# An mLSTM scan over 18 turns, reordered, with its normalised outputs written by POOL in one product with a broadcast column

### What is the reference?

```python
def step(carry, xs):
    C, n, m = carry
    qt, kt, vt, it, lf = xs
    bcum = jnp.cumsum(lf, axis=1)
    dmat = bcum[:, :, None, :] - bcum[:, None, :, :] + it[:, None, :, :]
    dmat = jnp.where(causal, dmat, -jnp.inf)
    inter = bcum + m[:, None, :]
    m_t = jnp.maximum(inter, jnp.max(dmat, axis=2))
    w_intra = jnp.exp(dmat - m_t[:, :, None, :])
    w_inter = jnp.exp(inter - m_t)
    qk = jnp.einsum('bthd,bshd->btsh', qt, kt) * w_intra
    num = jnp.einsum('btsh,bshe->bthe', qk, vt) + w_inter[..., None] * jnp.einsum('bhed,bthd->bthe', C, qt)
    den = jnp.sum(qk, axis=2) + w_inter * jnp.einsum('bhd,bthd->bth', n, qt)
    hout = num / jnp.maximum(jnp.abs(den), jnp.exp(-m_t))[..., None]
    m_new = m_t[:, -1]
    w_s = jnp.exp(bcum[:, -1:, :] - bcum + it - m_new[:, None, :])
    decay = jnp.exp(bcum[:, -1] + m - m_new)
    C_new = decay[..., None, None] * C + jnp.einsum('bsh,bshe,bshd->bhed', w_s, vt, kt)
    n_new = decay[..., None] * n + jnp.einsum('bsh,bshd->bhd', w_s, kt)
    return (C_new, n_new, m_new), hout
```

### What was edited?

The scan's block is rewritten. The staging copies are gone: every engine reads `gate_cols` and `qT` directly. The row broadcast goes into a PSUM tile with two halves and is issued two turns ahead, as are the argument, the exponentials and the key weights. Lines taken out that the listing above shows are left out of the diff, but for the main ones. ACT multiplies the state's product by the inter weight, in four instructions, where DVE did it in one. The product of numerator and reciprocal, which DVE did, is one POOL instruction with the reciprocal as a broadcast column; it writes `ml_h` directly where the other direction has not written yet, and otherwise writes `ml_h_turn`, which a second POOL instruction adds. `num`, `inter` and `den` have two buffers. The context's state has a buffer of its own, so that the latent state is loaded at the start. The clearing of `ml_h` before the scan is gone.

```diff
--- before.py
+++ after.py
@@ -1975,7 +1975,6 @@
                     for t in range(NT):
                         pool.wait_ge(q_loaded[t % 2], 32 * (t // 2 + 1))
                         pool.tensor_scalar(kk[:, t], kk[:, t], W ** -0.5, None, ALU.mult).then_inc(k_scaled, 1)
-                    pool.memset(hs[:], 0.0)
                 @block.tensor
                 def _(pe):
@@ -2026,194 +2025,208 @@
         state_out, state_in = self.sem("ml_state_out"), self.sem("ml_state_in")
...
+        r_turned, inter_done, num_done, upd_done = (self.sem("ml_" + x) for x in ("r_turned", "inter_done", "num_done", "upd_done"))
+        arg_done, pt_done, summed, own, den_done, state_done = (self.sem("ml_" + x) for x in
+            ("arg_done", "pt_done", "summed", "vector", "den_done", "state_done"))
+        w_done, inter_scaled = self.sem("ml_w_done"), self.sem("ml_inter_scaled")
+        kw_done, decayed, h_done, h_added = (self.sem("ml_" + x) for x in ("k_weighted", "decayed", "h_done", "h_added"))
         with ExitStack() as s2:
...
+            CC = self.sb(s2, "ml_context_state", [P, 2, H, AUG])
             kw = self.sb(s2, "ml_k_weighted", [P, 2, H * W])
             arg = self.sb(s2, "ml_arg", [P, 2, H * P])
             wt = self.sb(s2, "ml_weights", [P, 2, H * P])
             pt = self.sb(s2, "ml_weighted", [P, 2, H * P])
...
+            inter = self.sb(s2, "ml_inter", [P, 2, H, AUG])
+            num = self.sb(s2, "ml_num", [P, 2, H, AUG])
+            hn = self.sb(s2, "ml_h_turn", [P, H, W])
+            den = self.sb(s2, "ml_den", [P, 2, 3, H])
+            rb = self.ps(s2, "ml_r_bank", [P, 2, 512])
             ab = self.ps(s2, "ml_num_banks", [P, 2, 2, 256])
             bb = self.ps(s2, "ml_inter_banks", [P, 2, 2, 256])
             ub = self.ps(s2, "ml_update_banks", [P, 2, 2, 256])
             halves = lambda x: x.rearrange("p (a b) e -> p a b e", a=2)
...
+            TURNS = 2 * NT
+            class Turn:
+                def __init__(self, n):
+                    step = n // 2
+                    self.n, self.d, self.first = n, n % 2, step == 0
+                    self.tile = 0 if step == 0 else (step if self.d == 0 else NT - step)
+                    self.adds = n == 1 or step > NT // 2
+                    self.added = sum(1 for i in range(n) if i == 1 or i // 2 > NT // 2)
+            turns = [Turn(n) for n in range(TURNS)]
             with nc.Block() as block:
                 @block.sync
                 def _(sync):
+                    sync.dma_start(CT[:], self.t["state"]).then_inc(state_in, 16)
                     sync.wait_ge(state_done, 2)
...
+                    sync.dma_start(self.t["new_state"], CC[:]).then_inc(state_out, 16)
                     sync.wait_ge(state_out, 16)
...
                 @block.gpsimd
                 def _(pool):
-                    def stage(n, d, tile, first):
...
-                        pool.tensor_copy(col[:, d], self.gate_cols[:, bass.ds(tile, 1), :, d, :].rearrange("p a q h -> p (a q) h")).then_inc(staged_c, 1)
-                        pool.tensor_copy(qs[:, d], qT[:, bass.ds(tile, 1), :].rearrange("p a x -> p (a x)")).then_inc(staged_q, 1)
...
-                    def decay(n, d):
...
-                    def add(n, d, tile, first):
...
+                    def weight_keys(x):
+                        if not x.first:
+                            pool.wait_ge(upd_done, x.n - 1)
+                        pool.tensor_tensor(kw[:, x.d].rearrange("p (h w) -> p h w", h=H), kk[:, x.tile].rearrange("p (h w) -> p h w", h=H),
+                                           self.gate_cols[:, x.tile, WS, x.d, :, None].broadcast_to([P, H, W]), ALU.mult).then_inc(kw_done, 1)
+                    def decay(x):
+                        pool.wait_ge(inter_done, x.n - 1)
+                        pool.tensor_tensor(CT[:, x.d], CT[:, x.d], self.gate_cols[:, x.tile, DEC, x.d, :, None].broadcast_to([P, H, AUG]),
+                                           ALU.mult).then_inc(decayed, 1)
+                    def output(x):
+                        pool.wait_ge(den_done, x.n + 1)
+                        out = hn[:] if x.adds else hs[:, x.tile]
+                        if x.adds and x.added:
+                            pool.wait_ge(h_added, x.added)
+                        pool.tensor_tensor(out, num[:, x.d, :, 0:W], den[:, x.d, 2, :, None].broadcast_to([P, H, W]), ALU.mult).then_inc(h_done, 1)
+                        if x.adds:
+                            pool.wait_ge(h_done, x.n + 1)
+                            pool.tensor_tensor(hs[:, x.tile], hs[:, x.tile], hn[:], ALU.add).then_inc(h_added, 1)
+                    weight_keys(turns[0])
+                    weight_keys(turns[1])
+                    for x in turns:
+                        if not x.first:
+                            decay(x)
+                        if x.n > 0:
+                            output(turns[x.n - 1])
+                        if x.n + 2 < TURNS:
+                            weight_keys(turns[x.n + 2])
+                    output(turns[TURNS - 1])
                 @block.tensor
                 def _(pe):
...
+                    def broadcast_rows(x):
+                        if not x.first:
+                            pe.wait_ge(arg_done, x.n - 1)
                         for h in range(H):
...
+                            mm = nc.tensor.transpose(rb[:, x.d, h * P:(h + 1) * P],
+                                                     self.gate_cols[:, x.tile, RR, x.d, h:h + 1].to_broadcast([P, P]), self.ident)
                         mm.then_inc(r_turned, 1)
...
+                    broadcast_rows(turns[0])
+                    broadcast_rows(turns[1])
+                    for x in turns:
+                        n, d = x.n, x.d
+                        v = lambda h: vv[:, x.tile, h, :]
+                        if not x.first:
                             pe.wait_ge(state_in, 16)
...
+                            if n >= 4:
+                                pe.wait_ge(state_done, n - 1)
+                                pe.wait_ge(inter_scaled, n - 2)
+                            elif n == 3:
+                                pe.wait_ge(inter_scaled, 1)
                             for h in range(H):
...
+                                mm = nc.tensor.matmul(bb[:, h // 2, h % 2, 0:AUG], qT[:, x.tile, h * P:(h + 1) * P], CT[:, d, h], start=True, stop=True)
                             mm.then_inc(inter_done, 1)
...
                         pe.wait_ge(pt_done, n + 1)
+                        if n > 0:
+                            pe.wait_ge(summed, n)
                         for h in range(H):
                             mm = nc.tensor.matmul(ab[:, h // 2, h % 2, 0:AUG], pt[:, d, h * P:(h + 1) * P], v(h), start=True, stop=True)
                         mm.then_inc(num_done, 1)
...
+                        pe.wait_ge(kw_done, n + 1)
+                        if n > 0:
                             pe.wait_ge(state_done, n)
                         for h in range(H):
                             mm = nc.tensor.matmul(ub[:, h // 2, h % 2, 0:AUG], kw[:, d, h * P:(h + 1) * P], v(h), start=True, stop=True)
                         mm.then_inc(upd_done, 1)
...
+                        if n + 2 < TURNS:
+                            broadcast_rows(turns[n + 2])
                 @block.scalar
                 def _(act):
...
+                    def weights(x):
+                        act.wait_ge(arg_done, x.n + 1)
+                        if not x.first:
+                            act.wait_ge(pt_done, x.n - 1)
                         for h in range(H):
                             cols = slice(h * P, (h + 1) * P)
...
+                            op = nc.scalar.activation(wt[:, x.d, cols], arg[:, x.d, cols], ACT.Exp, bias=self.gate_cols[:, x.tile, A, x.d, h:h + 1])
+                        op.then_inc(w_done, 1)
+                    def scale_inter(x):
+                        act.wait_ge(inter_done, x.n - 1)
+                        if x.n >= 4:
+                            act.wait_ge(summed, x.n - 1)
+                        for h in range(H):
+                            op = nc.scalar.activation(inter[:, x.d, h], bb[:, h // 2, h % 2, 0:AUG], ACT.Copy,
+                                                      scale=self.gate_cols[:, x.tile, WI, x.d, h:h + 1])
+                        op.then_inc(inter_scaled, 1)
+                    weights(turns[0])
+                    weights(turns[1])
+                    for x in turns:
+                        if not x.first:
+                            scale_inter(x)
+                        if x.n + 2 < TURNS:
+                            weights(turns[x.n + 2])
                 @block.vector
                 def _(dve):
...
+                    link = Link(dve, own)
+                    def weight_arg(x):
+                        mask = self.par("mask_fwd" if x.d == 0 else "mask_bwd")
+                        dve.wait_ge(r_turned, x.n + 1)
```

(96 more changed lines are left out.)

10 lines of the change are left out of this document (removed).

### Where does the old version spend its time?

The page is one execution under the profiler, slowest core; times in us unless marked ns, Lnnn a source line. Parts: engine busy times, 40 slices in busy tenths (PEclk is TensorE's granted clock), DMA queues, the critical chain, the costliest instruction groups (busy, mean ns, idle before and its releaser), DMA issues. The chain is left out here.

```text
span 3891.1 us, 51407 instructions
## 1 busy us (share of the span) xinstructions
PE 3370.2 (87%) x17312; PEld 2930.7 (75%) x17312; DVE 2036.8 (52%) x3664; ACT 1111.2 (29%) x2499; POOL 1825.4 (47%) x1704
## 2 busy tenths in 40 slices
PE   5989876467777999999996877888879799999999
PEld 3777735356666999999995665777768699999998
DVE  3789846677734233333334677888872333333333
ACT  4111121356622111011012116888860401101100
POOL 0631114445530544554552546888850255446445
PEclk9999987679988999999998887999999899999999
DMA  5168740210020111011001212000011111110111
GB/s 189 55 243 297 273 139 12 84 28 15 11 92 11 55 55 43 32 54 42 34 33 49 90 66 50 17 16 16 13 47 46 60 38 43 49 38 32 54 43 49
DMA packets 137945, 254.02 MB, mean 65 GB/s; under 512 B 65400, under 2 KB 81048, under 8 KB 133824
## 3 DMA queue, kind: packets, MB, share of 16 engines
q1 hardware_dynamic: 137744, 252.39, 19.0%
q10 hardware_dynamic: 80, 0.08, 0.0%
HBM read 208.30 MB, written 44.91 MB: 65 GB/s over the span
## 5 line engine op out<-in xcount | busy, mean ns | idle before, releaser
L836 POOL TENSOR_TENSOR x<-x,ff_gated 128x512 f32<-128x512 f32 x396 | 513.2, 1297 | 319.0 <-DVE ff_gated L921 296.7
L830 POOL TENSOR_TENSOR ff_lo<-ff_raw,ff_hi 128x1024 fp32r<-128x1024 f32 x132 | 329.0, 2500 | 547.1 <-ACT ff_hi L797 547.1
L921 DVE TENSOR_TENSOR ff_gated<-ff_y_banks,gate_tokens 128x512 f32<-128x512 f32 x396 | 274.0, 692 | 412.4 <-PE ff_y_banks L895 412.4
L630 PE MATMUL tile_sum<-w_hi,tokens_hi 128*128 128x512 f32 x1008 | 404.8, 402 | 76.8 <-DVE w_lo L661 45.3
L797 ACT ACTIVATE ff_hi<-ff_raw 128x1024 fp32r<-128x1024 f32 x132 | 137.9, 1060 | 1118.7 <-PE ff_y_banks L895 720.5
L910 DVE TENSOR_TENSOR ff_silu<-ff_silu,ff_up_banks 128x384 f32<-128x384 f32 x132 | 72.6, 550 | 718.2 <-PE ff_up_banks L866 718.2
L631 PE MATMUL tile_sum<-w_lo,tokens_hi 128*128 128x512 f32 x1008 | 401.9, 399 | 0.0
L632 PE MATMUL tile_sum<-w_hi,tokens_lo 128*128 128x512 f32 x1008 | 401.0, 398 | 0.0
L862 PE MATMUL ff_gate_banks<-tokens_hi,ff_hi 128*128 128x384 f32 x1056 | 354.5, 336 | 19.4 <-POOL ff_lo L830 19.4
L863 PE MATMUL ff_gate_banks<-tokens_lo,ff_hi 128*128 128x384 f32 x1056 | 354.0, 335 | 0.0
L863 PE MATMUL ff_up_banks<-tokens_lo,ff_hi 128*128 128x384 f32 x1056 | 353.2, 334 | 0.0
(11 more groups left out here) (257 smaller groups left out, 7472.2 us busy)
## 6 DMA issues: line engine op xcount, KB each, us to landing
ff_raw<-in_w_ffn SPq DMA_DIRECT2D x132, 512.0 KB, 3.2
mod_unit<-in_w_mod SPq DMA_DIRECT2D x80, 512.0 KB, 5.6
scratch_mixer_in<-tile_out SPq DMA_DIRECT2D x90, 256.0 KB, 3.2
w_raw<-in_w_in_even SPq DMA_DIRECT2D x14, 1024.0 KB, 8.8
scratch_mod_acc<-qk_work SPq DMA_DIRECT2D x20, 512.0 KB, 6.6
mod_acc_back<-scratch_mod_acc SPq DMA_DIRECT2D x20, 512.0 KB, 4.8
q_double<-scratch_mixer_in SPq DMA_DIRECT2D x72, 128.0 KB, 2.5
mod_raw<-in_w_mod SPq DMA_DIRECT2D x8, 1024.0 KB, 6.4
```

The costliest lines, as they stand in the source:

```text
L630: nc.tensor.matmul(acc, self.hi[k // 4][:, k % 4, mine], w_hi, start=(k == 0), stop=False)
L830: pool.tensor_tensor(lo[:, u], raw[:, slot], hi[:, u].bitcast(F32), ALU.subtract).then_inc(lo_done, 1)
L836: pool.tensor_tensor(self.x[:, t, cols], self.x[:, t, cols], y[:, m % YB], ALU.add).then_inc(added, 1)
```

### What were the times without the change?

| | whole program | scan, 611 to 720 us |
|---|---|---|
| length, us | 3891.1 | 109.0 |
| PE busy, us | 3370.2 | 69.56 |
| DVE busy, us | 2036.8 | 76.34 |
| ACT busy, us | 1111.2 | 17.89 |
| POOL busy, us | 1825.4 | 58.78 |
| granted TensorE clock | 0.939 | 0.83 |

### What happened to the run time?

The edit saved 1.1% of the run time.

The kernel with the change took 3845.89 us (median of four, 3843.97 to 3846.97) against 3886.26 us before on the same chip (3884.76 to 3890.84): a ratio of 0.9894, 95% interval 0.9881 to 0.9906. That is 40 us or 1.1% less. The forecast was 3851 us, in a range of 3840 to 3865.

What follows compares the result with a forecast made beforehand. It took the mLSTM scan's serial turns as the bound, no engine being full. Fifteen spacings save 26 us, the state load 9, first turns 1 to 2, POOL's tail costs about 1: about 36 together, giving 3851 us, range 3840 to 3865.

Steps and rivals of the forecast that it cites:

- a DVE series with two waits: Old scan turn: DVE holds its end, waiting 1.2 us for broadcast rows and 1.34 us for ACT's four exponentials.
- The term that was too large: New scan turn: its links come to 5.3 us, so fifteen spacings save 15 x 1.7 = 26 us.
- The scaling: ACT's four new scalings in each turn, standing behind the exponentials: estimated at 1.3 us.
- the denominator: Denominator link of the new scan turn, between final sum and state update: 0.60 us.
- the update: State update link of the new scan turn, between denominator and argument: 0.65 us.
- priced the product: Normalised product in each scan turn: the change takes it from DVE, 0.69 us.
- strongest way to fail: Scan: POOL's outputs and DVE's SBUF operations slow each other, TensorE's clock falls; turn 7.5 us, time about 3888 us.
- POOL's share: POOL in a new turn: three products and, in half the turns, an add; 4.4 us, under 5.3.
- The state load: Between last context and first latent turn: 15.2 us, 8.3 PE idle for the load; 5.3 to 6 remain, saving 9.
- the forecast of slack: TensorE in the scan: it has slack at the clock it had.
- The cleared accumulator: Clearing ahead of the scan: it ended before the block did, so removing it saves nothing.

### Why was the prediction right?

**The main cause.** The scan is a series of turns, and the change shortened each turn from 7.02 to 4.93 us on the mean. Fifteen spacings give 31.4 of the 41.1 us that the scan lost; the step from context to latent chunks gives 9.0, the first turns 1.9, and POOL's longer tail takes 1.3 back. The whole program moved from 3886.26 to 3845.89 us. The turn is shorter because two 0.69 us products left DVE and because POOL's work, and the broadcast behind it, left the series.

**What the old turn was made of.** The prediction read it as a DVE series with two waits, 1.2 us for the broadcast rows and 1.34 us for the exponentials. The trace before shows another link. Timeline of three turns (start us, us, engine, line [idle before, what ended it]):

```profile
621.24 0.20 POOL L2079 COPY ml_cols<-gate_cols 128x24 f32<-128x24 f32 x1 [3.28 <-DVE ml_h_turn L2204]
...
623.95 1.27 POOL L2099 TENSOR_TENSOR ml_h<-ml_h,ml_h_turn 128x512 f32<-128x512 f32 x1
624.68 1.09 DVE L2181 TENSOR_TENSOR ml_weighted<-ml_weights,ml_scores 128x512 f32<-128x512 f32 x1 [1.34 <-ACT ml_weights L2160]
...
637.38 0.69 DVE L2175 SCALAR_TENSOR_TENSOR ml_arg<-ml_r_bank,params 128x512 f32<-128x512 f32 x1 [1.07 <-PE ml_r_bank L2122]
638.49 1.27 POOL L2099 TENSOR_TENSOR ml_h<-ml_h,ml_h_turn 128x512 f32<-128x512 f32 x1
639.41 0.89 DVE L2181 TENSOR_TENSOR ml_weighted<-ml_weights,ml_scores 128x512 f32<-128x512 f32 x1 [1.34 <-ACT ml_weights L2160]
...
643.98 0.69 DVE L2175 SCALAR_TENSOR_TENSOR ml_arg<-ml_r_bank,params 128x512 f32<-128x512 f32 x1 [0.41 <-PE ml_r_bank L2122]
645.75 1.26 POOL L2099 TENSOR_TENSOR ml_h<-ml_h,ml_h_turn 128x512 f32<-128x512 f32 x1
646.02 1.54 DVE L2181 TENSOR_TENSOR ml_weighted<-ml_weights,ml_scores 128x512 f32<-128x512 f32 x1 [1.34 <-ACT ml_weights L2160]
```

In all 14 turns in which the two met, the weighted scores ended 0.54 to 0.56 us behind the end of POOL's add, whether they had started early and taken 1.54 us or late and taken 0.86. The wait for the rows ranged from 0.41 to 1.10 us there, and the turn stayed at 7.26 to 7.28. So that wait lay in slack, and the series from one sum to the next ran through POOL. In us: sum 0.73, denominator 0.61, product and hand-over to POOL 0.76, POOL's copies, key weights and decay 2.71, its add 1.27, what was left of the scores 0.47, product by the inter weight 0.72, together 7.27 us. This is read from the trace; no run changed the old kernel in one of these links. Once POOL's work was out of the series the rows did count: with the staged rows put back in the changed kernel the turn took 5.43 us. It did not harm the forecast, because the saving was taken as the measured old spacing less a sum for the new turn. The 1.2 us were also too much: 9.2 of the 22.0 us behind them belong to the one turn behind the state load, and the 14 steady turns waited 0.76 us on the mean.

**What each part is worth, put back alone in the changed kernel.** The scan is 95.8 us in the changed kernel.

| put back | spacing, us | scan, us | longer by |
|---|---|---|---|
| nothing | 4.93 | 95.8 | |
| normalised product on DVE | 6.29 | 115.5 | 19.7 |
| the same, decay kept apart from it | 5.62 | 104.9 | 9.1 |
| product by the inter weight on DVE | 5.58 | 106.7 | 10.9 |
| broadcast rows from a staged copy | 5.43 | 106.5 | 10.7 |
| state load behind the store | 5.03 | 101.8 | 6.0 |

With the product kept apart from the decay the four add up to 36.7 of 41.1 us. The other 4.4 us were not isolated, and the prices are not bare ones, since each holds what the shifted instructions lose or gain beside POOL's. In the old order POOL's copies, key weights and decay also waited for the product itself, so parts were tied together in a way that no single run puts back.

**The term that was too large: the turn.** The prediction made it 5.3 us; it is 4.96 in the first eight spacings and 4.93 on the mean of all fifteen. Its order of links was right: sum, denominator, update, argument, exponentials, ACT's scaling. The scaling was put at 1.3 us from the four exponentials and the link took 1.12; the denominator 0.49 and not 0.60, the update 0.59 and not 0.65. Together that is the distance to 4.96. The fifteen spacings saved 31.4 us where 26 were forecast, which is the distance from 3851 to 3846. That the scaling and not the weighted scores ends this link holds in the first eight spacings, but barely: with POOL's key weights held back until the scores were done, the scores fell from 1.00 to 0.69 us, the turn stayed at 4.96 us, and DVE waited 0.42 us for ACT. In every second turn of the other half the scores, blocked by POOL's add, took 1.31 us and themselves set the sum's start.

**What it got right for too simple a reason.** It priced the product at its 0.69 us of duration in the old trace. That is the price in a DVE that has SBUF to itself. In the new schedule the product would have run beside POOL's decay of the state and taken 1.48 us: put back alone it cost 19.7 us, and with the decay moved out of its way 9.1. Giving it to POOL was therefore worth about twice its duration, and the 0.69 us of the old trace came from a POOL that was waiting for this product. The prediction named contention between the two engines as its strongest way to fail; it is there, but most of it fell on slack. In the first eight spacings the weighted scores' 0.31 us of it hides under ACT's scaling; in the next six it costs about 0.1 us each. It costs more at both ends: ahead of the first latent turn two small denominator instructions took 0.28 and 0.97 us instead of 0.17 and 0.16, and in the tail one took 1.03, which is 0.86 of the 1.3 us by which the tail grew. That the two engines would meet just where ACT's scaling runs anyway was not worked out ahead, so there was luck in it.

**POOL's share.** The forecast had POOL's four instructions at 4.4 us in the turns in which it adds, under the turn. They take 4.85 us there, because the key weights are held up beside DVE's scores and take 1.49 us, and POOL waits at most 0.34 us of a 5.07 us turn, but for the last two. POOL was nearly the limit.

**The state load.** 9 us were forecast for the step from the last context sum to the first latent one, and 9.0 measured (15.2 to 6.2). The load is not all of it. With the load alone put back behind the store the step is 11.8 us, 5.6 longer, and the scan 6.0 longer. The other 3.4 us of the step came from the rest of the change: from the start of the state's product to the first latent sum it takes 3.8 us with the load put back and took 6.3 before, since argument, exponentials and scores are now done ahead; from the last context sum to the store it takes 2.0 and not 2.7, from the store to the loaded state 5.9 and not 6.2.

**TensorE's clock is not the cause.** The granted clock in the scan rose from 0.83 (611 to 720 us before), a mix of the 1.2 and 2.4 GHz levels, to 1.00 (600 to 660 us after), with TensorE busy 43.2 of 60 us instead of 69.6 of 109. But before the change the state's product took 1.16 us in some turns and 2.09 in others, and the turn was 7.26 to 7.28 us in both. With the product on DVE the clock was 1.00 as well, with spacings of 6.29 us beside the decay and 5.62 apart from it. In the changed scan DVE waits only 1.8 us in all for TensorE's products of the latent turns, so the forecast of slack there held. Two of the kernels with a part put back ran at a lower clock in 600 to 660 us: 0.86 with the product by the inter weight on DVE, where DVE waits 0.6 us in all for TensorE, and 0.94 with the staged rows, where the broadcast took 1.11 us instead of 0.65 in three turns and these turns were 0.3 to 0.5 us longer than their neighbours, about 1 of that kernel's 10.7 us.

**The cleared accumulator.** No gain was forecast from taking it out. DVE ended the block before the scan at 583.66 us and the scan began at 583.96, while the clearing had ended at 582.6. The changed scan begins 3.9 us earlier, but the first transfer of the block before it was already issued 1.6 us earlier, in code that the change does not touch. The six kernels in which one thing of the changed scan was moved lack the clearing too, and their scans begin at 580.6 to 584.6 us, on both sides of 583.96, so no gain is shown.

### What carries over to other kernels?

In a loop of dependent turns, list what ends each wait of the engine that holds the chain, and sum one turn link by link; here DVE's busy share of 70% (76.3 of 109 us) did not give the turn, its series of links did. Then check the sum against several turns: where a wait varies and the turn does not, that wait lies in slack, and a long instruction may hide the link that ends last. When work moves between DVE and POOL, price it by where it will lie beside the other engine's SBUF instructions, not by its duration in the old trace: the same product was worth 0.69 or 1.48 us. A wait that keeps two such instructions apart can shorten the loop, if the one that is held back has slack.

### What did the runs show of the hardware?

A DVE instruction with both inputs in SBUF makes little progress while a POOL instruction runs that began before it. With the normalised product on DVE, the product that began 0.11 us behind a POOL instruction ended 0.54 us behind that instruction's end (627.69 against 627.15), and the weighted scores did the same in the changed kernel (611.76 against 611.21) and with the staged rows (628.73 against 628.19), that is 1.00 and 1.38 us for the same work, 0.55 and 0.54 us behind POOL's end. In the kernel before, they ended 0.54 to 0.56 us behind POOL's add in 14 turns. Alone the instruction takes 0.69. Small instructions are held as well: one on 128x4 elements took 1.03 us instead of 0.17. The POOL instruction that began first keeps its 1.04 to 1.05 us. Where DVE's began first, POOL's is the one held: key weights that began at 590.37, 0.14 us behind the scores, took 1.46 us instead of 1.04. DVE instructions that read one input from PSUM were not touched where they met POOL's: the state's update took 0.68 us in the changed kernel, where it and the decay both began at 613.10.

The Trainium skill, page "SBUF — State Buffer", section "SBUF: two separate sides", describes this: the port pair that DVE and GpSimd share is an exclusive lock, taken for the whole instruction by whichever starts first, a GpSimd operation or a DVE operation with two SBUF inputs (against a GpSimd operation that reads SBUF), and the other fully blocks. By that rule a product that starts 0.11 us behind the 1.05 us decay costs the remaining 0.94 us on top of its own 0.69, an estimate of 1.63 us. The trace agrees in the main: 1.48 us beside the decay, 0.15 less than the estimate, and 0.69 us without it.
